# Unread matmuls in the light parts of a recurrent mixer

### Which function is being tuned?

```python
for i in range(DEPTH):
    proj = rms_norm(h, mix_norm_g[i], NORM_EPS) @ w_in[i]
    o_a = rwkv7_time_mix(p_a, ...)      # 4 heads of 64: the recurrent part
    o_b = diff_attention(p_b, ...)      # 4 heads, two softmax maps each
    o_c = short_conv(p_c, ...)
    h = h + concatenate([o_a, o_b, o_c]) @ w_out[i]
    hn = rms_norm(h, ffn_norm_g[i], NORM_EPS)
    h = h + (swiglu(hn, ...) if i == 0 else moe_swiglu(hn, ...))   # dense, then top 2 of 8 experts

# inside rwkv7_time_mix, one step per token:
sa = einsum('bhvk,bhk->bhv', S, a_t)
S = S * w_t + sa * b_t + v_t * k_t
y_t = einsum('bhvk,bhk->bhv', S, r_t)
```

### Which lines change?

A table `busy_r` is filled once with 512 columns of constants. `keep_clock(count, width)` issues `count` products of its first 128 columns with its first `width` columns, written to the end of PSUM bank 7, where nobody reads them. Six of 256 columns stand before each of the six half products of the 16-token tile, two of 512 behind each group of products in the chain. The chain also waits for all evictions of the half products first, as bank 7 is shared.

```diff
+        busy_r = sb("busy_r", [P, 4 * P], F32R)
...
+            act.activation(busy_r[:], cst[:, 0:4 * P], ACT.Copy).then_inc(S.busy_set, 1)
...
+            def keep_clock(count, width):
+
+                for _ in range(count):
+                    mm(ps[:, 7, 4 * P - width:4 * P], busy_r[:, 0:P], busy_r[:, 0:width], start=True, stop=True,
+                       skip_group_check=True)
+
...
                     pe.wait_ge(S.mat_ev, (3 + HALVES) * g + 3 + k)
+                    if i == 2:
+                        keep_clock(6, 2 * P)
                     for p in range(2):
...
             def chain(l):
                 pe.wait_ge(S.wt_act, 6 * l + 6)
+                pe.wait_ge(S.mat_ev, 3 * (3 + HALVES) * (l + 1))
...
                         ins.then_inc(S.u_mm, 1)
+                        keep_clock(2, 4 * P)
...
                     ins.then_inc(S.st_mm, 1)
+                    keep_clock(2, 4 * P)
...
             def rwkv(l):
+                pe.wait_ge(S.busy_set, 1)
                 token_rows(l)
...
                 pe.wait_ge(S.mask_set, 2)
+                pe.wait_ge(S.busy_set, 1)
```

More of the change, by code:

```diff
@@ L333, in build @@
             "consts_in", "params_act", "params_pool", "x_in", "lora_w_in", "out_stored", "router_in",
-            "eps_set", "mask_set", "pads_zero", "vcol_mm", "vcol_ready", "vhalf_ready", "dve_chain", "pool_chain",
+            "eps_set", "mask_set", "busy_set", "pads_zero", "vcol_mm", "vcol_ready", "vhalf_ready", "dve_chain", "pool_chain",
             "x_mm", "h_ready", "sq_ready", "nsum_mm", "root_ready", "kk_max", "rs_ready", "hn_ready",
```

### Where does the old version spend its time?

One profiled execution on the slowest core, in us unless ns is written; L12 is line 12 of the kernel. 1 busy time (PEld: TensorE's weight loads), 2 busy tenths in 40 slices (PEclk: granted clock), 3 DMA queues, 4 the chain that ended last, 5 costly groups with the idle time before them and its releaser, 6 DMA issues.

```text
span 1578.4 us, 23206 instructions
## 1 busy us (share of the span) xinstructions
PE 1497.0 (95%) x9119; PEld 1217.8 (77%) x9119; DVE 1069.4 (68%) x1142; ACT 840.6 (53%) x832; POOL 49.5 (3%) x43
## 2 busy tenths in 40 slices
PE   5999889999998998888999999999999999999997
PEld 4987667999998987667777777777777777777775
DVE  4565532544434655533788988889888898888986
ACT  3444312434333453311576776767767677676774
POOL 1104000000000112000000000000000000000000
PEclk9998859999999998759899999999999999999998
DMA  8430002755425430004697989979899798997992
GB/s 253 147 134 1 2 1 86 232 164 185 160 73 171 151 104 1 1 1 176 247 358 264 382 330 350 392 283 384 327 350 390 283 386 335 341 389 284 388 352 107
DMA packets 190524, 353.85 MB, mean 224 GB/s; under 512 B 6936, under 2 KB 81008, under 8 KB 190336
## 3 DMA queue, kind: packets, MB, share of 16 engines
q1 hardware_dynamic: 188640, 352.65, 61.9%
q10 hardware_dynamic: 1568, 0.34, 0.1%
q0 software_dynamic: 256, 0.01, 0.0%
HBM read 351.92 MB, written 1.05 MB: 224 GB/s over the span
## 4 chain that ended last, share of the span: by engine, by line
PE 88%; DVE 7%; ACT 3%; issue 1%; DMA 1%; SPq 0%; DVEq 0%; ACTq 0%
PE ps L1752 67%; PE ps L1393 7%; PE ps L1474 2%; PE ps L1885 1%; PE ps L1934 1%; PE ps L1438 1%; PE ps L1404 1%; PE ps L1700 1%; DVE hnT L886 1%; ACT wp_hi L580 1%; ACT arena L705 1%; PE ps L1483 1%; DMA arena<-in_x 1%; PE ps L1583 1%; PE ps L1717 1%
## 5 line engine op out<-in xcount | busy, mean ns | idle before, releaser
L1170 DVE TENSOR_TENSOR w_lo<-ring_small,w_hi 128x2048 fp32r<-128x2048 f32 x191 | 435.9, 2290 | 137.4 <-ACT w_hi L729 137.4
L729 ACT ACTIVATE w_hi<-ring_small 128x2048 fp32r<-128x2048 f32 x191 | 365.1, 1916 | 176.2 <-PE ps L1752 176.2
L1752 PE MATMUL ps<-w_hi,xm_hi 128*96 128x512 f32 (+1 forms) x768 | 290.5, 378 | 0.7 <-DVE w_lo L1170 0.7
L1752 PE MATMUL ps<-w_hi,xm_lo 128*96 128x512 f32 (+1 forms) x768 | 288.6, 376 | 0.0
L1752 PE MATMUL ps<-w_lo,xm_hi 128*96 128x512 f32 (+1 forms) x768 | 287.1, 374 | 0.0
L1170 DVE TENSOR_TENSOR w_lo<-arena,w_hi 128x2048 fp32r<-128x2048 f32 x109 | 249.6, 2290 | 46.8 <-ACT w_hi L729 45.8
L729 ACT ACTIVATE w_hi<-arena 128x2048 fp32r<-128x2048 f32 x109 | 209.7, 1923 | 115.3 <-PE ps L1752 115.3
L1752 PEld LDWEIGHTS ps<-w_hi,xm_lo 128*96 128x96 f32 x768 | 124.2, 162 | 44.7
L1752 PEld LDWEIGHTS ps<-w_lo,xm_hi 128*96 128x96 f32 x768 | 124.5, 162 | 42.4
L1752 PEld LDWEIGHTS ps<-w_hi,xm_hi 128*96 128x96 f32 x768 | 124.4, 162 | 42.2 <-issue 1.1
L1752 PE MATMUL ps<-w_hi,hm_hi 128*96 128x512 f32 x352 | 139.5, 396 | 0.0
(11 more groups left out here) (265 smaller groups left out, 2228.4 us busy)
## 6 DMA issues: line engine op xcount, KB each, us to landing
ring_small<-in_moe_w_gate SPq DMA_DIRECT2D x58, 1024.0 KB, 8.4
ring_small<-in_moe_w_up SPq DMA_DIRECT2D x57, 1024.0 KB, 7.3
ring_small<-in_moe_w_down SPq DMA_DIRECT2D x48, 1024.0 KB, 7.7
arena<-in_moe_w_down SPq DMA_DIRECT2D x40, 1024.0 KB, 8.8
arena<-in_moe_w_gate SPq DMA_DIRECT2D x32, 1024.0 KB, 10.7
arena<-in_moe_w_up SPq DMA_DIRECT2D x32, 1024.0 KB, 10.5
ring_small<-in_w_in SPq DMA_DIRECT2D x24, 1024.0 KB, 5.4
ring_small<-in_ffn_w_gate SPq DMA_DIRECT2D x11, 1024.0 KB, 5.2
```

The lines of the kernel that those rows point to most:

```text
L729: act.activation(w_hi[:, g % PARTS, :], slot(slot_no), ACT.Copy).then_inc(S.hi_ready, 1)
L1170: dve.tensor_tensor(w_lo[:, g % PARTS, :], slot(slot_no), w_hi[:, g % PARTS, :], ALU.subtract).then_inc(S.lo_ready, 1)
L1752: ins = mm(out, lhs[a], rhs[b], start=first and k == 0, stop=last and k == 2)
```

### How fast was the old version?

| | before |
| --- | --- |
| median of 3 runs (lowest, highest) | 1579.62 us (1578.63, 1582.52) |
| profiled execution: its own time, span | 1580.18 us, 1578.4 us |
| PE busy | 1497.0 us (95%) |
| PE weight load busy | 1217.8 us (77%) |
| VectorE busy | 1069.4 us (68%) |
| ScalarE busy | 840.6 us (53%) |
| chain that ended last: PE, VectorE, ScalarE | 88%, 7%, 3% |
| mean granted clock | 0.943 |

### What happened to the run time?

The kernel now needs 0.8% more time.

The kernel became slower: 1593.05 us (median of 11 runs, 1587.05 to 1598.44) against 1580.51 us of the kernel before on the same chip (11 runs, 1578.63 to 1582.52), a ratio of 1.008 with a 95% interval of 1.0065 to 1.0096. The profiled execution took 1591.52 us with a span of 1589.7 us, and its mean granted clock is 0.953; before it was 0.943. The clock went up and so did the time.

The account below looks back on a forecast made before the run. PE at half clock bounds the stretch: 58 us become 43 (25 work, 12.5 added, 5 waits), 15 us less per layer, 30 for two, less 2 for VectorE's turnaround: 1552 us, range 1540 to 1590 us 8 times in 10.

Parts of the forecast that it names:

- That PE at half clock sets the pace in the stretch: Small tile and chain, second layer: half clock for 58 us, PE busy some 51 of them, stretch on the path.
- That the added products hold the clock: From the 16-token tile through the chain, the added work keeps TensorE's clock at full, so 58 us become 43 per layer.
- That at full clock the work shrinks by about half and the waits stay small: Same stretch, per layer: 51 us of PE work shrink to about 25, with 5 us of waits remaining.
- The price of the fillers: Added products in tile and chain: 0.12 and 0.25 us each at full clock, 12.5 us per layer, 25 at half.
- The way to the other side: Clock falls behind the small tile's first products, fillers run at half clock: 18 us more per layer, 1616 us; slower 0.22.

### Why was the prediction wrong?

The forecast was 1552 us, faster; measured were 1593.05 us against 1580.51 us, 0.8% slower. Below, the added products that nobody reads are called fillers, and the tile is the small one of 16 tokens; groups of six fillers stand before its six half products, and pairs of fillers stand in the chain.

**That PE at half clock sets the pace in the stretch: right, as far as it went.** Before the change PE was busy 35.00 of 40 us there at a clock of 0.50, and a statement that takes 0.72 us at full clock took 1.28 us.

**That the added products hold the clock: wrong. This is the step that failed.** With the change the clock fell 2.5 and 1.0 us behind the small tile's first quad product, in the first layer at 184.2 us, although the first group of fillers stood at 182.24 us. They follow a stretch of light work (16x16 products and a wait of 1.32 us), and no filler stands ahead of it. With six more products of 512 columns ahead of the tile the fall came 5.3 and 7.3 us behind the same product. With twelve instead of six products per group the clock fell at the same place (182.5 us) and was back ahead of the third group (189.3 us). In these runs the place of the fillers set when the clock fell, and their amount when it came back. The Trainium skill, page "TensorE: Matmul & The Clock Gate", section "What's actually happening", says that the default state of the clock is throttled and that activity releases it; the return to 1.00 behind the second group of twelve, in a window with PE busy 5.00 of 5 us, agrees.

**That at full clock the work shrinks by about half and the waits stay small: right in the main, but only seen with other amounts of fillers.** The sum let 51 us of half-clock work become 25, with 5 us of waits. Two parts of a layer were seen nearly at full clock. With fillers added at every light place (twelve before each half product, and more ahead of the tile, ahead of its last products and at the chain's start), the part of the first layer from the tile's first quad product to the chain's first product took 26.7 us: 13.6 us of products that were there before (19.8 before the change), 1.2 us of waits (2.2) and 11.9 us of fillers. With the chain's fillers alone, the part from there to the long run of products with `w_out` took 39.1 us in the first layer of a run of 1572.14 us: 25.6 us of the old products (39.1 us of 43.8 before the change), 2.1 us of waits (4.7) and 11.4 us of fillers. Over both parts the old products went from 58.9 to 39.2 us, with about 3 and 5 us of these parts still at half clock.

**The price of the fillers: too small.** Estimated were 0.12 and 0.25 us per product of 256 and 512 columns, 12.5 us per layer at full clock (36 and 32 of them at these prices make 12.3). Measured are 0.98 us for a group of six and 0.73 us for a pair at full clock, 1.65 and 1.22 us at half clock. These durations overlap a little with what follows; from the start of a group to that of the next product it is 0.91 and 0.66 us, 16 us per layer for six groups and sixteen pairs. A group of twelve took 2.93 us at half clock and 1.70 at full, a difference of 0.103 us per product. The Trainium skill, page "TensorE: Matmul & The Clock Gate", section "Wait — 56ns, not 53.3ns?", spaces back-to-back products by N / 1.2 GHz when throttled and N / 2.4 GHz plus about 2.5 ns when not; for 256 columns that is a difference of 0.104 us by estimate from the page, and the trace agrees.

**The way to the other side: right in kind.** It was that the clock falls all the same and the fillers run at half clock, for 1616 us. It came to 1593 us, because the clock came back inside the chain: at 238.7 us in the first layer and already at 692.8 us in the second, where the part from the chain's first product to the long run of products with `w_out` took 40.3 instead of 43.5 us.

**The main cause.** The fillers in front of the tile's half products are the loss: they do not hold the clock, most of them run at half clock, and they take more time than the clock and the waits give back. With them alone, and none in the chain, the kernel took 1591.53 us (ratio 1.0074, 1.0057 to 1.0091), and the tile's part grew from 22.0 to 26.6 and 27.8 us. With the chain's fillers alone it took 1581.45 us (ratio 0.9997, 0.9978 to 1.0017), and the tile's part was unchanged at 22.03 us. In the profile of the whole change the tile's part brings 4.5 and 5.9 of the 11.3 us that the span grew, the chain's part +3.5 and -3.2 us, and filling the table 0.7 us. In the tile's part (from its first quad product to the chain's first product) of the two layers the fillers take 8.3 and 8.6 us, and the rest shrinks by 3.8 and 2.7 us only. Holding the clock there took more fillers, and they cost more than it gave: 11.9 us against about 7 us.

**What stays open.** The tile with exactly six products per group at full clock throughout was not seen. An estimate from the run with fillers everywhere: 26.7 us, less six times the difference of 0.72 us between a group of twelve (1.70) and of six (0.98), less 0.92 and 1.29 us for the two groups that run adds inside this part, gives 20.2 us if no wait takes the freed place. Held in this way the tile would gain about 1.8 us per layer on the 22.0 us of before. With the chain's part at its best, 39.1 instead of 43.8 us, that makes 6.6 us per layer where 15 us were forecast: by this estimate a held clock would have made the kernel faster, but by less than half of the forecast. Why the clock falls at that point of the light work, and what amount and place of fillers would hold it through both parts, is not shown.

### What carries over to other kernels?

What a half clock costs in a stretch bounds what can be gained by holding it, and fillers that hold it take PE time from the same stretch. Compare the two at full clock, with the amount of fillers that does hold it: here 11.9 us of fillers bought about 7 us in the small tile, while in the chain 11.4 us of them bought about 16 us in the run where the clock came back early. Fillers in front of products on the path cost their time whether the clock comes back or not; those that stood ahead of the light work fell partly into a wait (1.32 us became 0.30). Read the time of each part by rows that both kernels have, since a higher mean clock can go with a longer span: 0.953 with 1589.7 us here, 0.943 with 1578.4 us before.

### What did the runs show of the hardware?

The clock can fall without any idle time of PE. In the profile of the whole change it fell at 675.7 us (0.57 in the window from 675 us), and no row of PE's timeline from 669 us to there has idle time in front of it; PE was busy 5.00 of 5 us from 670 to 675 us. The last products before the fall were in part small (16x16 and 16x64).

The mean clock differs from run to run of the same program, and the time with it. With the chain's fillers alone, runs at a mean clock of 0.960 to 0.963 took 1572 to 1575 us and runs at 0.950 to 0.955 took 1581 to 1584 us, while the runs of the kernel before lie between 1578.4 and 1582.5 us. That the clock came back at another moment in the slower ones is likely but not seen, as one run was profiled.
